# Cache entries without pages brought as keys and values apart, and the next keys of a place asked for after its scores

## The diff under test

Each transfer of a window or cross entry becomes two, one of the keys (the first half of every partition) and one of the values, with a family of signals for the values, `values_ready`. Scores wait for the keys (`kv_ready`), and the product with the values waits for the values. For window pairs 2 and 3 and cross pairs 2 and 3 the keys are asked for once the scores of the pair before in that place are done (`s_psum`), the values, as before, once that pair's product with the values is done. In the other pairs the moment of asking stays, and both keys go ahead of both values, but for cross pair 1, where each sequence has its keys and values together.

```diff
--- before.py
+++ after.py
@@ -88,6 +88,9 @@
 SCORES_AT = [0 if d else 3 for d in DECODE]
 
 
+LAST_IN_CACHE = max(n for k, n in PLACES[0] if k == "win_dec")
+
+
 def place_of(kind, n):
 
     return int((kind, n) in PLACES[1])
@@ -97,6 +100,12 @@
 
     items = PLACES[place_of(kind, n)]
     return sum(NPG if k == "diff_dec" else 1 for k, _ in items[:items.index((kind, n)) + 1])
+
+
+def value_transfers(kind, n):
+
+    items = PLACES[place_of(kind, n)]
+    return sum(k != "diff_dec" for k, _ in items[:items.index((kind, n)) + 1])
 
 
 
@@ -284,6 +293,7 @@
 
         w_ready = [signal(f"w_ready{i}", 16 * SLOTS // RING) for i in range(RING)]
         w_used = signal("w_used", SLOTS, RING)
+        values_ready = [signal(f"values_ready{i}", 16 * value_transfers(*PLACES[i // 2][-1])) for i in range(4)]
         kv_ready = [signal(f"kv_ready{i}", 16 * transfers(*PLACES[i // 2][-1])) for i in range(4)]
         bias_in = sem("bias_in")
         x_in = sem("x_in")
@@ -482,10 +492,17 @@
                         sp.dma_start(entry("diff_dec", g, b2, 512 * pg, 512), src)\
                             .then_inc(kv_ready[2 * place_of("diff_dec", g) + b2].sem, 16)
 
-                def whole_entry(name, kind, g, b2):
-                    n = a[name].shape[3]
-                    src = a[name][l:l + 1, 2 * g + b2:2 * g + b2 + 1].rearrange("a b p c -> (a b p) c")
-                    sp.dma_start(entry(kind, g, b2, 0, n), src).then_inc(kv_ready[2 * place_of(kind, g) + b2].sem, 16)
+                def part_of_entry(name, kind, g, b2, part, ready):
+                    n = a[name].shape[3] // 2
+                    src = a[name][l:l + 1, 2 * g + b2:2 * g + b2 + 1, :, n * part:n * part + n].rearrange("a b p c -> (a b p) c")
+                    sp.dma_start(entry(kind, g, b2, n * part, n), src)\
+                        .then_inc(ready[2 * place_of(kind, g) + b2].sem, 16)
+
+                def keys_in(name, kind, g, b2):
+                    part_of_entry(name, kind, g, b2, 0, kv_ready)
+
+                def values_in(name, kind, g, b2):
+                    part_of_entry(name, kind, g, b2, 1, values_ready)
 
                 def diff_pair(g):
 
@@ -500,19 +517,34 @@
                         pages(numbers, g, b2)
 
                 def win_pair(g):
-                    sp.wait_ge(o_psum.sem, o_psum.upto(l, after(*(("diff_dec", g + 2) if g < 2 else ("win_dec", g - 2)))))
+                    if g < 2:
+                        sp.wait_ge(o_psum.sem, o_psum.upto(l, after("diff_dec", g + 2)))
+                    else:
+                        sp.wait_ge(s_psum.sem, s_psum.upto(l, after("win_dec", g - 2)))
                     for b2 in range(2):
-                        whole_entry("wkv", "win_dec", g, b2)
+                        keys_in("wkv", "win_dec", g, b2)
+                    if g >= 2:
+                        sp.wait_ge(o_psum.sem, o_psum.upto(l, after("win_dec", g - 2)))
+                    for b2 in range(2):
+                        values_in("wkv", "win_dec", g, b2)
 
                 def cross_pair(g):
+                    if g == 0:
+                        sp.wait_ge(o_psum.sem, o_psum.upto(l, after("win_dec", LAST_IN_CACHE)))
+                    if g == 1:
+                        for b2 in range(2):
+                            sp.wait_ge(w_used.sem, w_used.upto(l, POS_MIX + H_XO // 2 - (0 if b2 else 2)))
+                            keys_in("ckv", "cross_dec", g, b2)
+                            values_in("ckv", "cross_dec", g, b2)
+                        return
+                    if g >= 2:
+                        sp.wait_ge(s_psum.sem, s_psum.upto(l, after("cross_dec", g - 2)))
                     for b2 in range(2):
-                        if g == 0 and b2 == 0:
-                            sp.wait_ge(o_psum.sem, o_psum.upto(l, after("win_dec", 3)))
-                        elif g == 1:
-                            sp.wait_ge(w_used.sem, w_used.upto(l, POS_MIX + H_XO // 2 - (0 if b2 else 2)))
-                        elif b2 == 0:
-                            sp.wait_ge(xv_psum.sem, xv_psum.upto(l, g - 1))
-                        whole_entry("ckv", "cross_dec", g, b2)
+                        keys_in("ckv", "cross_dec", g, b2)
+                    if g >= 2:
+                        sp.wait_ge(xv_psum.sem, xv_psum.upto(l, g - 1))
+                    for b2 in range(2):
+                        values_in("ckv", "cross_dec", g, b2)
 
                 def outputs_of_projections():
 
@@ -838,6 +870,12 @@
                     place = place_of(kind, n)
                     for r in kv_ready[2 * place:2 * place + 2]:
                         pe.wait_ge(r.sem, r.upto(l, 16 * transfers(kind, n)))
+
+                def values_of(kind, n):
+
+                    place = place_of(kind, n)
+                    for r in values_ready[2 * place:2 * place + 2]:
+                        pe.wait_ge(r.sem, r.upto(l, 16 * value_transfers(kind, n)))
 
                 def scores(i, first):
                     kind, n = ITEMS[i]
@@ -931,6 +969,8 @@
                     kind, n = ITEMS[i]
                     t = pT_of(i)
                     pe.wait_ge(t_done.sem, t_done.upto(l, BEFORE[i] + BATCHES[i]))
+                    if kind in ("win_dec", "cross_dec"):
+                        values_of(kind, n)
                     if i > first and kind != "cross_dec":
                         pe.wait_ge(o_done.sem, o_done.upto(l, i))
                     if kind in ("diff_dec", "win_dec"):
```

## What the kernel has to compute

```python
def dilated_sample(q, k_new, v_new, k_buf, v_buf, bias_b):
    ...
    k_all = jnp.concatenate([k_buf, k_new], 1)
    v_all = jnp.concatenate([v_buf, v_new], 1)
    for win, dil in DIL_PATTERNS:
        ...
        s = jnp.einsum('bthd,btjhd->bthj', q, kg).astype(jnp.float32) * dh ** -0.5
        ...
        p, lse = softmax_stats(s)
        outs.append(jnp.einsum('bthj,btjhd->bthd', p, vg.astype(jnp.float32)))
        lses.append(lse)
    return combine_by_denominator(outs, lses)

def cross_sublayer(x, mk, mv, w_q, w_o, g, b):
    B, T, _ = x.shape
    q = (x @ w_q).reshape(B, T, H_X, DH_X)
    s = jnp.einsum('bthd,bmhd->bhtm', q, mk).astype(jnp.float32) * DH_X ** -0.5
    p = jax.nn.softmax(s, axis=-1)
    o = jnp.einsum('bhtm,bmhd->bthd', p, mv.astype(jnp.float32)).reshape(B, T, D_MODEL).astype(x.dtype)
    return layer_norm(DEEPNORM_ALPHA * x + o @ w_o, g, b)
```

## The kernel as it stood

| | before |
|---|---|
| median of 3 runs (lowest, highest) | 1843.94 us (1840.77, 1849.38) |
| profiled execution: its own time | 1845.08 us |
| its span | 1843.4 us |
| TensorE matmul busy | 1730.7 us (94%) |
| VectorE, ScalarE busy | 927.0 us (50%), 670.4 us (36%) |
| mean granted TensorE clock | 0.968 |
| DMA, mean over the span | 173 GB/s |
| a window transfer of 1536 KB, issue to landing | 8.1 us (`cache`), 10.7 us (`ring`) |
| a cross transfer of 2048 KB, issue to landing | 11.2 us (`cache`), 7.8 us (`ring`) |

### Profiler output for the unedited kernel

One profiled execution on the slowest core, in us unless ns is written; L12 is line 12 of the kernel. 1 busy time (PEld: TensorE's weight loads), 2 busy tenths in 40 slices (PEclk: granted clock), 3 DMA queues, 4 the chain that ended last, 5 costly groups with the idle time before them and its releaser, 6 DMA issues.

```text
span 1843.4 us, 29845 instructions
## 1 busy us (share of the span) xinstructions
PE 1730.7 (94%) x12302; PEld 1584.7 (86%) x12302; DVE 927.0 (50%) x1501; ACT 670.4 (36%) x935; POOL 114.8 (6%) x220
## 2 busy tenths in 40 slices
PE   7999999977899799999999999999779988999997
PEld 6999998745789589999999999986459877999997
DVE  5545354456564464544455444544565534654434
ACT  3432234334343243333253432433433432443322
POOL 0000100000000000000100001000000000000010
PEclk9999999979899999999999999999889999999998
DMA  7443463578345733434434434656863565344342
GB/s 247 145 152 119 151 232 120 203 264 364 116 138 189 284 121 137 156 132 137 168 115 160 138 132 142 229 193 209 316 253 114 180 229 193 107 154 142 131 142 76
DMA packets 62898, 319.40 MB, mean 173 GB/s; under 512 B 8922, under 2 KB 11354, under 8 KB 37706
## 3 DMA queue, kind: packets, MB, share of 16 engines
q0 software_dynamic: 31104, 205.53, 32.0%
q1 hardware_dynamic: 31690, 112.36, 16.2%
HBM read 307.08 MB, written 10.79 MB: 172 GB/s over the span
## 4 chain that ended last, share of the span: by engine, by line
PE 86%; DVE 6%; DMA 5%; ACT 3%; issue 1%; SPq 0%; DVEq 0%; ACTq 0%
PE ps L627 22%; PE ps L629 21%; PE ps L628 21%; PE ps L594 5%; PE ps L743 2%; PE ps L745 2%; PE ps L744 2%; DMA cache<-in_wkv 2%; PE ps L948 1%; DMA ring<-in_ckv 1%; DVE bn L1505 1%; PE ps L860 1%; PE ps L741 1%; PE ps L740 1%; DMA cache<-in_ckv 1%
## 5 line engine op out<-in xcount | busy, mean ns | idle before, releaser
L627 PE MATMUL ps<-x_high,w_high 128*128 128x320 f32 x1408 | 438.9, 312 | 1.0 <-DVE w_low L1450 0.9
L628 PE MATMUL ps<-x_low,w_high 128*128 128x320 f32 x1408 | 437.7, 311 | 0.0
L629 PE MATMUL ps<-x_high,w_low 128*128 128x320 f32 x1408 | 437.5, 311 | 0.0
L1148 ACT ACTIVATE w_high<-ring 128x2048 fp32r<-128x2048 f32 (+1 forms) x152 | 256.7, 1690 | 468.6 <-PE ps L629 468.1
L1450 DVE TENSOR_TENSOR w_low<-ring,w_high 128x2048 fp32r<-128x2048 f32 (+1 forms) x152 | 305.7, 2011 | 139.9 <-ACT w_high L1148 139.5
L627 PEld LDWEIGHTS ps<-x_high,w_high 128*128 128x128 f32 x1408 | 266.8, 190 | 2.5 <-DVE w_low L1450 1.9
L628 PEld LDWEIGHTS ps<-x_low,w_high 128*128 128x128 f32 x1408 | 266.9, 190 | 0.0
L629 PEld LDWEIGHTS ps<-x_high,w_low 128*128 128x128 f32 x1408 | 266.6, 189 | 0.0
L563 POOL DMA_DIRECT2D ring<-in_w x216 | 114.6, 531 | 1691.9 <-PE ps L629 1233.2
L627 PE MATMUL ps<-h_high,w_high 128*128 128x320 f32 x704 | 219.9, 312 | 0.0
L629 PE MATMUL ps<-h_high,w_low 128*128 128x320 f32 x704 | 217.5, 309 | 0.0
(11 more groups left out here) (307 smaller groups left out, 2414.8 us busy)
## 6 DMA issues: line engine op xcount, KB each, us to landing
ring<-in_w POOLq DMA_DIRECT2D x152, 1024.0 KB, 5.1
ring<-in_w POOLq DMA_DIRECT2D x64, 704.0 KB, 4.3
cache<-in_dkv SPq DMA_DIRECT2D x96, 256.0 KB, 5.6
cache<-in_ckv SPq DMA_DIRECT2D x8, 2048.0 KB, 11.2
ring<-in_ckv SPq DMA_DIRECT2D x8, 2048.0 KB, 7.8
ring<-in_wkv SPq DMA_DIRECT2D x8, 1536.0 KB, 10.7
cache<-in_wkv SPq DMA_DIRECT2D x8, 1536.0 KB, 8.1
ring<-in_dkv SPq DMA_DIRECT2D x32, 256.0 KB, 4.1
```

The costliest lines, as they stand in the source:

```text
L627: mm(out, wh, xh, start=first, stop=False)
L628: mm(out, wh, xl, start=False, stop=False)
L629: return mm(out, wl, xh, start=False, stop=last)
L1148: fn(w_high[:, pos % 2, 0:n], ring[:, pos % RING, 0:n], ACT.Copy).then_inc(hi_w.sem, 1)
```

## On the chip

The edit saved 1.1% of the run time.

| | before | after |
|---|---|---|
| median | 1845.93 us (4 runs) | 1824.05 us (4 runs, 1822.13 to 1832.41) |
| ratio to before, 95% interval | | 0.9892 (0.9859 to 0.9926) |
| profiled execution, its own time | 1845.08 us | 1832.41 us |
| its span | 1843.4 us | 1830.7 us |
| mean granted TensorE clock of that execution | 0.968 | 0.968 |

The ratio is worth 20 us (its interval, 14 to 26 us). What follows compares these two traces first.

What follows compares the result with a forecast made beforehand. TensorE's stops for whole cache entries, 18.9 us, were taken to bound the attention stretches; 6 us from windows plus 8 from cross attention, minus 1 for waits and issues, made 13 us less: 1831 us, range 1823 to 1840.

Steps and rivals of the forecast that it cites:

- What bounds the kernel there: Attention stretches of both layers: TensorE stands before some scores until a whole cache entry has landed, 18.9 us on the path.
- Halving the bytes ahead of the scores: Before scores: an entry lands in 8 to 11 us; half the bytes gives back 4 to 5, above the 2.7 us stop.
- The values need no new stop: Before the products with the values: the next transposes and a softmax cover the values, so no new stop was expected.
- The earlier asking for keys: Window and cross attention: later keys are asked for after the preceding scores of that place; no size of its own.
- the softmax of the prompt item ahead takes over from the stop: Window items: 0.7 us of a 2.62 us stop returns as a wait; of 10.5 us for windows, 6 count.
- The cross attention, counted at 8 us: Cross attention of both layers: of 8.4 us of stops before scores, 8 us were counted as gain.
- 1 us for doubled waits and issues: Semaphore waits and issues, doubled by the change: a cost put at 1 us against the gain.
- The strongest way to the other side: Values land late before twelve or so values products, 2 us each; near 1856 us; slower by over 0.5%: chance 0.04.

## Review

### Why the prediction was right, and what its sum missed

The forecast was 1831 us within 1823 to 1840; the median is 1824.05 us, inside the range near its lower end, and faster by over 0.5% as held most likely. By the ratios, before and after differ by 20 us in the first runs and by 19 us in the repeated ones, and by 16.8 us, give or take 1.5, at equal clock (each kernel read at the same mean granted clock, off a line through all single runs). The sum said 13 us. So the mechanism was right and the sum too small: 13 us lies below the intervals of all three gains. That the time fell into the range is owed to the range's width.

- *What bounds the kernel there.* The forecast said that TensorE stood before the scores until a whole entry, keys and values, had landed: 18.9 us in both layers. This was right, and it is the main cause of the outcome. With keys and values in transfers of their own, but the scores made to wait for the values too, the same 18.9 us of stops came back and the kernel took 1843.2 us, against 1841.71 us before the change on the same chip. With that wait moved to the product with the values, it took 1824.22 us, against 1843.83 us before the change, and no stop for a window or cross entry was left.
- *Halving the bytes ahead of the scores gives back 4 to 5 us, more than the longest stop.* Right for the pair that was read. Of the transfers that the scores of window pair 1 wait for in layer 0, the later landed 9.9 us after it was asked for when it was a whole entry, and 5.9 us after when it was the keys.
- *The values need no new stop.* Right. After the change the trace has no wait on a transfer before any product with the values of windows or cross attention.
- *The earlier asking for keys, named as a second reason.* It wasn't needed: with every transfer asked for at its old moment the gain was 16.5 us at equal clock, against 16.8 us with the earlier asking. Where the scores still wait for keys and values, the earlier asking alone is worth 8.5 us by the ratio (7.4 us at equal clock) and leaves 9.2 us of stops. The Trainium skill has the rule in "DMA: Bandwidth & Descriptors", section "Rules for kernel authors": issue early, wait on the semaphore late. Both halves of it showed here: the early issue removed half of the stops, and the late wait all of them.
- *In the windows, the softmax of the prompt item ahead takes over from the stop.* Right in mechanism and size: 0.7 us was forecast for the item whose stop was 2.62 us, and 0.79 us was measured. It happens at all six window items behind a prompt item, 4.4 us in total, so that 10.5 us of stops become 6.1 us; 6 were counted. With only the window entries changed the kernel gained 5 us by the ratio and 7.1 us, give or take 1.2, at equal clock.
- *The cross attention, counted at 8 us.* This term of the sum was too small. From the start of the first scores to the start of the last products its two stretches shortened by 9.55 us in the traces, as each stop costs some 0.2 us beyond its idle time. With only the cross entries changed the kernel gained 15.5 us, of which 10.4 us, give or take 1.5, at equal clock. The other 5 us go with a mean granted clock of 0.9735, against 0.9710 before.
- *1 us for doubled waits and issues.* This term was too large: no row shows it. SyncE issued four transfers in 2.03 us where it issued two in 0.80 us, off the path, and the stop for "issue" before the scores is 1.3 us in both traces.
- *The clock* was not in the sum, and it moved the time both ways. In the window stretches it fell to half once the stops were gone. The products of window pair 1 took 2.18 to 2.79 us in both layers of all four traced kernels without window stops (the changed one twice, the one with the old moments of asking, the one with only the windows changed). They took 1.52 us in all three traced kernels whose window stops are those of before (the one before, the one with only the cross entries changed, the one with separate transfers whose scores wait for both at the old moments). So part of what the windows won was paid back at once: over both layers their stretches took 73.1 us on average in the three kernels with the stops (72.71, 73.25, 73.30) and 71.0 us in the four without (73.66, 70.55, 70.29, 69.50), 2.1 us less where the idle time fell by 6.1 us. In the cross attention no such loss shows on balance: from the first scores to the projection behind, its two stretches took 95.8, 97.5 and 102.4 us in the three kernels with all of its stops and 85.3 to 88.5 us in the four without. The means are 11.3 us apart, for 8.4 us of stops, but these are single traces and differ by up to 6.6 us among themselves.

The strongest way to the other side, values that land late because keys share the engines with them, did not occur in any trace.

What stays open: whether the 2 to 3 us by which the ratios exceed the 16.8 us belong to the change. The mean clock over the runs is 0.9715 to 0.9736 in the four kernels that took away stops before the cross scores, all or in part, and 0.9695 to 0.9721 where they are as before. Single runs of one kernel spread wider than that (0.966 to 0.976 before the change), so this is a correlation and not a cause that was shown. Between the two profiled executions of before and after, 6.95 of 12.7 us lie in stretches of projections that the change doesn't touch.

### What to carry to other kernels

When an engine waits for a transfer, ask which of its bytes the next instruction reads: a semaphore for that part alone, with the second wait moved to where the rest is used, removed 18.9 us of stops here, while the whole entries landed no sooner: with the same transfers and one wait for all of them the 18.9 us were back. Count what the stop was covering; here a softmax took back 4.4 of 10.5 us in the windows and nothing in the cross attention. And when two remedies aim at the same stop (wait for less, ask sooner), try each alone: here the first did it all, and the second alone about half.

### What the hardware showed that was not expected

In these traces TensorE's granted clock fell in stretches of small products from which idle time had been removed. In the stretch 425 to 432 us of layer 0 after the change, TensorE was busy 6.37 of 7.00 us and was granted 0.54 of its clock; the busy share is high in part because everything takes longer at half clock. The execution with the stops had 4.63 busy of 6.00 us in the same items and a granted clock of 1.00. The engine had been at full clock for the 2 us before it fell, busy for 1.15 us of them (423 to 425 us). Here are the first instructions behind the fall in the timeline after:

```profile
425.53 1.08 PE L916 MATMUL ps<-fm 32*128 32x256 f32 x4
426.54 1.75 PE L626 MATMUL ps<-ident,arena 128*128 128x128 f32 x7
428.93 2.79 PE L988 MATMUL ps<-cache,arena 128*32 128x128 f32 x48 [0.63 <-ACT arena L1316]
```

The kernel whose keys are asked for earlier but whose scores wait for keys and values keeps one such stop and lacks another. It keeps the stop before the scores of window pair 1 (2.84 and 2.64 us in the two layers), and the products of that pair took 1.52 us. It has none before the scores of window pair 3, and from their start to the start of the products of that pair it took 8.80 and 8.71 us at a granted clock of 0.81 and 0.82. In this kernel, then, the window stretches slowed where the stop was missing and not where it was kept. A missing stop alone doesn't bring the fall either: with only the windows changed, the same rows of pair 3 took 7.20 and 7.19 us at full clock.

In layer 1 of the three kernels with all window stops the fall came at another place, right behind a stop. Before the change, with only the cross entries changed, and with separate transfers whose scores wait for both, scores took 2.79 us behind stops of 2.42, 2.54 and 2.71 us. The timeline rows of the kernel with only the cross entries changed, and of the one whose scores wait for both:

```profile
1313.94 2.79 PE L905 MATMUL ps<-cache,qw 128*32 128x512 f32 x16 [2.54 <-DMA cache<-in_wkv]
```

```profile
1338.51 2.79 PE L905 MATMUL ps<-cache,qw 128*32 128x512 f32 x16 [2.71 <-DMA cache<-in_wkv]
```

But stops of the same length passed at full clock elsewhere: in layer 0 before the change the scores behind a stop of 2.62 us took 1.50 us, and so did those behind the stops of 2.84 and 2.64 us above. A stop's length alone doesn't tell whether the clock will fall, and what makes it fall is not shown by these runs.
